# Latents scaled between the convolution taps, up-projections ahead of the second half of the convolution gate, and a narrow latent projection for the context tokens of layer 2

## The chip, the cores and the metric

The kernel runs on one core of a Trainium2 chip. TensorE (PE) multiplies matrices into PSUM, VectorE (DVE) and ScalarE (ACT) read PSUM and work on SBUF, GpSimd (POOL) and SyncE (SP) mostly issue DMAs. Each engine takes its instructions strictly in the order of its own program, and semaphores tie the five programs together. The metric is the device time of the kernel in microseconds (us), as a median over runs; lower is better.

## The reference

Two layers over 256 latent tokens and 256 context tokens of width 1024, each a mixer and a mixture of experts, all in float32. Only the mixer is touched by the change, and only the part that prepares the branches:

```python
def prepare(h, l, P, rope):
    cq, ckv, kpe, conv_in, gq, gk, gv, gate_logits = split_cols(h @ P['w_in'][l])
    q = (rms_norm(cq, P['mla_q_norm'][l]) @ P['mla_w_uq'][l]).reshape(b, n, MLA_HEADS, MLA_QK)
    kv = (rms_norm(ckv, P['mla_kv_norm'][l]) @ P['mla_w_ukv'][l]).reshape(b, n, MLA_HEADS, MLA_NOPE + MLA_V)
    # rms_norm and rotary positions of q_nope, q_pe, k_nope, k_pe, q_g, k_g
    ...
def conformer_conv(u, l, P):
    a, gt = jnp.split(u, 2, axis=-1)
    y = a * jax.nn.sigmoid(gt)
    y = depthwise_conv(y, P['conv_w'][l], P['conv_b'][l])           # 31 taps over time, 512 channels
    y = jax.nn.silu(layer_norm(y, P['conv_ln_g'][l], P['conv_ln_b'][l]))
    return y @ P['conv_w_o'][l]
def mix(...):
    ...
    merged = g[..., 0, :] * o_mla + g[..., 1, :] * o_conv + g[..., 2, :] * o_gqa
    return merged @ P['w_out'][l]
```

`cq` has 256 columns, `ckv` 128, `kpe` 32: together the 416 columns that the kernel calls the latents. In the second (last) layer the context tokens give only keys and values, so their `cq` is used by nothing.

## The kernel before

Tokens are cut into NT = 4 tiles of 128: two latent, two context. T is the number of tiles that a layer carries as queries: 4 in layer 1 (`l` = 0), 2 in layer 2 (`l` = 1). The hidden state lies transposed in `hT`, and weights stream through four slabs of 2 MB, each reloaded by SP once the product that used it last has filled its PSUM bank. The eight banks are handed out by a plan that is fixed when the program is built: `bank.plan` calls stand in the order of PE's program, and products rotate through banks 0 to 3 (`lo`) or 4 to 7 (`hi`). A product waits until its bank's former content has been read.

The order of the work is written out by hand, engine by engine. For each layer PE does, in this part:

1. `b1`, `b2`: the two halves of the convolution's input; `b0`: the latents (416 columns, four tiles); `yT`: the gated convolution input transposed, after the first tile of `b0`.
2. `b4`, `b3`: keys, values and queries of the grouped attention; `g10`: first half of the convolution gate.
3. `cT`: the scaled latents transposed; `cvb`: the convolved rows transposed; `g11`: second half of the gate; `zT`: the layer-normed rows transposed (from `ybuf`).
4. `uq`, `ukv`: the up-projections of the latents; `o1`: the output product of the convolution branch; then the attention, which interleaves the modulation products of later stages.

DVE does the 31 taps of the convolution (L1400, L1403: four instructions to a tap), then scales the latents (`cn`, L1379 to L1386), then computes the squares and sums of the grouped attention's heads (`statistics(parts_a)`), waits for their root, applies the gains and rotary positions (`gains`), layer-norms the convolved rows (L1504 to L1514), and does the same statistics and gains for the up-projected heads (`parts_b`), between which the gated convolution output is written to `merged` (L1489). ACT copies PSUM to SBUF and computes all roots, sigmoids and Silus; its program has the root of the latents' means (L1012) and the root of the first heads (L1014) ahead of the first gate half (L1021) and the copies of `cT` (L1027).

Of the kernel before, what the change touches and what calls it, by code (L numbers as in the profile page):

```python
# [13 lines left out]
P = 128  # L14
# [104 lines left out]
def backbone(nc, a, consts, out):  # L119
    with ExitStack() as ctx:  # L120
# [37 lines left out]
        headT = sb("headT", o, [2, 2, NT * P])  # L158
        htile = sb("htile", o, [2, D]); o += 2048
# [180 lines left out]
        def plan_layer(l):  # L340
# [13 lines left out]
            for c in range(4):  # L354
                bank.plan((l, "yT", c), hi)
# [10 lines left out]
            for t in range(T):  # L366
                bank.plan((l, "g", 1, 1, t), lo)
            for c in range(4):
                bank.plan((l, "zT", c), hi)
            for t in range(NT):  # L370
# [4 lines left out]
                bank.plan((l, "ukv", t, 1), lo)  # L375
            for hf in range(2):
                for t in range(T):
                    bank.plan((l, "o", 1, hf, t), hi)
# [167 lines left out]
        def _(pe):  # L546
# [56 lines left out]
            for l in range(DEPTH):  # L603
# [7 lines left out]
                def project(name, t, w, key=None):  # L611
                    sl = wait_slab(pe, l, name)
                    product(key or (l, name, t), [hT[:, k, t * P:(t + 1) * P] for k in range(KC)], [sl[:, k, 0:w] for k in range(KC)], w)
# [16 lines left out]
                for t in range(NT):  # L630
                    bank.wait_read(pe, (l, "h", t, 0))
                    bank.wait_read(pe, (l, "h", t, 1))
                    project("b0", t, W_CQKV)
                    if t:
                        continue
# [19 lines left out]
                for t in range(T):  # L655
                    project("g11", t, HALF, key=(l, "g", 1, 1, t))
                for t in range(T):
                    bank.wait_read(pe, (l, "cvb", t))
                for c in range(4):
                    transposes((l, "zT", c), [(ybuf[:, t, c * P:(c + 1) * P], t * P) for t in range(T)])  # L660

# [5 lines left out]
                for t in range(NT):  # L667
# [4 lines left out]
                    for hf in range(2):  # L672
                        product((l, "ukv", t, hf), [cT[:, 2, t * P:(t + 1) * P]], [ukv[:, hf * HALF:(hf + 1) * HALF]], HALF)

# [237 lines left out]
        def _(act):  # L912
# [21 lines left out]
            for l in range(DEPTH):  # L934
# [56 lines left out]
                copy_of((l, "b0", 0), cqkv[:, 0, :], pb((l, "b0", 0))[:, 0:W_CQKV])  # L991
# [962 lines left out]
```

## Time and profile before

| | |
|---|---|
| median of 3 runs | 1695.94 us (1693.91 to 1696.46) |
| the profiled execution's own time | 1692.18 us |
| its span | 1690.3 us |
| PE busy | 1513.1 us (90%) |
| DVE busy | 609.5 us (36%) |
| ACT busy | 346.1 us (20%) |
| mean DMA rate | 214 GB/s |
| mean granted TensorE clock | 0.95 |

A row of the timeline is a run of like instructions: its start and length in us, engine, line of the source, operation, what it writes and reads with the shape, how many, and in brackets the idle time of the engine just ahead of it with what ended that idle time. Float32 products are recorded as two matmuls each, so a product of one tile over eight chunks of K shows as x16. In 128x512, 512 is the number of columns.

### The profile page before, as it was taken

The numbers are of one execution on the slowest core, as the hardware profiler recorded it, in microseconds if no ns is written. First come the engines' busy times: TensorE is split into PE (matmuls) and PEld (weight loads), VectorE is DVE, ScalarE is ACT, GpSimd is POOL, SyncE is SP. The second block draws the span as 40 slices with busy tenths as digits, with TensorE's granted clock in tenths as the row PEclk, the third lists the DMA queues.
The fourth block names the chain that finished last, engine by engine and source line by source line (L and its number), as shares of the span: only waits on it lengthen the run. The fifth ranks groups of instructions, "written<-read, shape, count | busy, mean of one in ns | idle before, by whom it ended". The sixth has DMA issues, their size and how long they took to land.

```text
span 1690.3 us, 17635 instructions
## 1 busy us (share of the span) xinstructions
PE 1513.1 (90%) x6617; PEld 774.6 (46%) x6617; DVE 609.5 (36%) x1575; ACT 346.1 (20%) x724; POOL 106.5 (6%) x181
## 2 busy tenths in 40 slices
PE   3899799999999999469999685998899996899998
PEld 1455354567644444424443232554466444444443
DVE  1239957455411113401001016697453114212122
ACT  1111132346400011101111011223254011111111
POOL 3000000220000000310000011000300000000000
PEclk9999999899999999579999896999899997899999
DMA  9312212893104054659989983333831456799994
GB/s 328 133 64 81 100 50 97 310 371 123 45 0 149 0 218 155 234 204 394 397 338 397 398 326 126 129 139 122 313 119 33 149 213 259 268 384 395 394 392 193
DMA packets 154812, 360.93 MB, mean 214 GB/s; under 512 B 7112, under 2 KB 11584, under 8 KB 154736
## 3 DMA queue, kind: packets, MB, share of 16 engines
q1 hardware_dynamic: 139776, 318.69, 50.9%
q0 software_dynamic: 11680, 30.18, 5.0%
q10 hardware_dynamic: 3280, 11.01, 1.7%
q8 instruction: 52, 0.85, 0.2%
q14 instruction: 24, 0.20, 0.0%
HBM read 342.45 MB, written 17.40 MB: 213 GB/s over the span
## 4 chain that ended last, share of the span: by engine, by line
PE 40%; DVE 8%; DMA 4%; SPq 3%; issue 1%; ACT 0%; POOL 0%; DVEq 0%; POOLq 0%; ACTq 0%
PE bank L788 19%; PE bank L600 13%; DVE cv L1403 3%; PE bank L828 2%; PE bank L823 2%; SPq L463 2%; PE bank L578 2%; DMA slab<-in_moe_w_gate 2%; DMA slab<-in_moe_w_down 1%; PE bank L569 1%; SPq L465 1%; PE bank L757 0%; DMA y_d<-yg 0%; DVE tmp L1448 0%; PE bank L879 0%
## 5 line engine op out<-in xcount | busy, mean ns | idle before, releaser
L600 PE MATMUL bank<-slab,hT 128*128 128x512 f32 (+2 forms) x1312 | 536.2, 567 | 4.7 <-ACT hT L975 3.2
L600 PEld LDWEIGHTS bank<-slab,hT 128*128 128x128 f32 x1312 | 250.0, 191 | 278.4 <-issue 269.4
L788 PE MATMUL bank<-slab,xgT 128*64 128x512 f32 x992 | 221.1, 602 | 11.1 <-DMA slab<-in_moe_w_gate 6.5
L788 PEld LDWEIGHTS bank<-slab,xgT 128*64 128x64 f32 x992 | 80.4, 139 | 147.8 <-issue 147.8
L1403 DVE SCALAR_TENSOR_TENSOR cv<-ypad,convc,cv 128x512 f32<-128x512 f32 (+1 forms) x240 | 127.2, 611 | 0.0
L788 PE MATMUL bank<-slab,hhT 128*64 128x512 f32 x544 | 120.5, 595 | 2.4 <-DMA slab<-in_moe_w_down 1.2
L600 PE MATMUL bank<-headT 64*128 64x512 f32 (+3 forms) x192 | 92.5, 565 | 11.6 <-DVE headT L1540 8.4
L1565 DVE TENSOR_TENSOR tmp<-bank,sgt 128x512 f32<-128x512 f32 x24 | 16.6, 691 | 220.8 <-ACT sgt L1098 220.8
L569 PE MATMUL bank<-slab,sT 128*2 128x256 f32 x768 | 50.7, 423 | 28.8 <-DMA slab<-in_w_mod 25.4
L788 PEld LDWEIGHTS bank<-slab,hhT 128*64 128x64 f32 x544 | 41.9, 137 | 69.5 <-issue 66.5
L1546 DVE TENSOR_REDUCE mxs<-bank 128x1 f32<-128x512 f32 (+1 forms) x96 | 57.6, 601 | 42.1 <-PE bank L600 40.4
L923 ACT ACTIVATE probT<-bank 128x512 f32<-128x512 f32 (+1 forms) x96 | 50.5, 526 | 99.3 <-PE bank L578 99.1
L1743 DVE TENSOR_TENSOR hh<-bank,sg 128x512 f32<-128x512 f32 x11 | 7.6, 692 | 165.4 <-PE bank L788 165.4
L1076 ACT ACTIVATE prob<-bank,nmax 128x512 f32<-128x512 f32 (+1 forms) x96 | 58.9, 614 | 26.6 <-DVE nmax L1547 25.6
L578 PEld LDWEIGHTS bank<-cst,prob 128*128 128x128 f32 x320 | 37.7, 144 | 43.9 <-issue 42.3
L1098 ACT ACTIVATE sgt<-bank 128x512 f32<-128x512 f32 x24 | 14.3, 597 | 210.8 <-PE bank L600 210.7
L788 PE MATMUL bank<-spare,xgT 128*64 128x512 f32 x224 | 50.8, 606 | 4.9 <-DMA spare<-in_moe_w_up 4.9
L578 PE MATMUL bank<-cst,prob 128*128 128x128 f32 x320 | 53.9, 283 | 0.0
L1767 POOL DMA_DIRECT2D biasq<-in_b_mod x48 | 24.9, 526 | 394.2 <-DVEq L1525 393.2
L828 PE MATMUL bank<-ynear,combT 128*128 128x512 f32 x80 | 38.6, 627 | 9.3 <-DVE ynear L1280 9.3
L569 PEld LDWEIGHTS bank<-slab,sT 128*2 128x2 f32 x768 | 20.3, 92 | 55.8 <-issue 40.4
L578 PE MATMUL bank<-cst,htile 128*128 128x128 f32 x112 | 17.9, 320 | 29.5 <-DVE htile L1320 29.5
(306 smaller groups left out, 1522.6 us busy)
## 6 DMA issues: line engine op xcount, KB each, us to landing
slab<-in_moe_w_gate SPq DMA_DIRECT2D x28, 2048.0 KB, 20.6
slab<-in_moe_w_down SPq DMA_DIRECT2D x28, 2048.0 KB, 19.0
slab<-in_w_mod SPq DMA_DIRECT2D x24, 2048.0 KB, 9.0
slab<-in_moe_w_up SPq DMA_DIRECT2D x24, 2048.0 KB, 20.4
slab<-in_w_in SPq DMA_DIRECT2D x18, 2048.0 KB, 8.0
y_d<-normg POOLq DMA_DIRECT2D x1, 8192.0 KB, 29.2
slab<-in_w_out SPq DMA_DIRECT2D x4, 2048.0 KB, 10.4
spare<-in_moe_w_up SPq DMA_DIRECT2D x8, 1024.0 KB, 11.8
```

Of the source, the lines that this page charges most:

```text
L463: sp.dma_start(part[:], src[:, at:at + n, :]).then_inc(m_in[slot], 16)
L569: mm = pe.matmul(pb(key)[32 * j:32 * j + 2, 0:QUAD], sT[:, k:2 * KC:KC], halves[j // 2][:, k, j % 2 * QUAD:(j % 2 + 1) * QUAD], start=k == ...
L578: mm = pe.transpose(pb(key)[0:n, c:c + k], src, ident[0:k, 0:k])
L600: mm = pe.matmul(pb(key)[0:rows, c:c + n], lhs[k], rhs[k], start=k == 0, stop=k == len(lhs) - 1)
L788: mm = pe.matmul(out[v * CAP:(v + 1) * CAP, :], lhs[:, k, v * CAP:(v + 1) * CAP], chunk(l, slots[v], c), start=k == 0, stop=k == len(chunk ...
L823: mm = pe.matmul(X[hf][:, c * P:(c + 1) * P], htile[:, t, (4 * hf + c) * P:(4 * hf + c + 1) * P], pick[:, t, :], start=t == 0, stop=t == T ...
L828: return pe.matmul(SUMS[2 * t + hf][:], combT[:, t, :], ynear[:, hf * HALF:(hf + 1) * HALF], start=first, stop=True, skip_group_check=True)
L923: bank.read(act.activation(dst, src, ACT.Copy), key)
L1076: bank.read(act.activation(prob[:, i % 2, 0:n * P], pb(key)[:, 0:n * P], ACT.Exp, bias=nmax[:, i % 4:i % 4 + 1], scale=scale, accum_out=rs ...
L1403: ins = STT(out=acc, in0=src, scalar=convc[:, c, w:w + 1], in1=acc, op0=ALU.mult, op1=ALU.add)
L1546: step(dve.reduce_max(mxs[:, i % 4:i % 4 + 1], pb(key)[:, 0:n * P], AX))
L1767: pool.dma_start(dst, row.to_broadcast([dst.shape[0], row.shape[-1]])).then_inc(done, 16)
```

## The change

- **Latents.** DVE's scaling is cut in two: `latent_means` (two instructions) stands in front of tap 8 in layer 1 and tap 12 in layer 2, `latents` (the reciprocal and the scalings) one tap later. ACT's root of the means moves ahead of its `b4` copies.
- **Up-projections.** PE does `uq` and `ukv` ahead of `g11`; `zT` stands ahead of the last tile of `g11`. The layer-normed rows get a tile of their own, `yln`, in place of `ybuf`, because `q_tm` shares the memory of `ybuf`. ACT follows: the copies of the up-projections stand ahead of the root of the layer norm, and the root of the first heads (`first_roots`) stands between the first and the second tile of these copies.
- **Layer 2.** `yT` stands ahead of `b0`, and `b0` of the two context tiles leaves out the 256 columns of `cq` (160 columns in place of 416).

```diff
+            for c in range(4):
+                bank.plan((l, "yT", c), hi)
             for t in range(NT):
                 bank.plan((l, "b0", t), lo)
...
+                if T < NT:
+                    conv_inputs()
+                for t in range(NT):
+                    bank.wait_read(pe, (l, "h", t, 0))
+                    bank.wait_read(pe, (l, "h", t, 1))
+                    project("b0", t, W_CQKV, c0=0 if t < T else QR)
+                    if t == 0 and T == NT:
+                        conv_inputs()
...
+                for t in range(T):
+                    if t == T - 1:
+                        for v in range(T):
+                            bank.wait_read(pe, (l, "cvb", v))
+                        for c in range(4):
+                            transposes((l, "zT", c), [(yln[:, v, c * P:(c + 1) * P], v * P) for v in range(T)])
+                    project("g11", t, HALF, key=(l, "g", 1, 1, t))
...
                 ins.then_inc(s["csq"], 1)
+                act.wait_ge(s["csq"], 3)
+                act.activation(cstat[:], cstat[:], ACT.Sqrt).then_inc(s["csq"], 1)
                 for t in range(NT):
                     copy_of((l, "b4", t), gkv[:, t, :], pb((l, "b4", t))[:, 0:2 * GKV * GD])
...
+                def first_roots():
+
+                    act.wait_ge(s["st"], 1)
+                    act.activation(stat[:, :, 0:HEAD_A], stat[:, :, 0:HEAD_A], ACT.Sqrt).then_inc(s["st"], 1)
...
                 for t in range(NT):
+                    if t == 1:
+                        first_roots()
                     if t < T:
                         q2 = q_tm[:, t].rearrange("p h d -> p (h d)")
...
+                act.wait_ge(s["lnv"], 1)
+                act.activation(mv[:, 0:T, 1:2], mv[:, 0:T, 1:2], ACT.Sqrt).then_inc(s["lns"], 1)
+                for t in range(T - 1):
+                    conv_gate(1, t)
...
                 act.wait_ge(s["st"], 3)
                 act.activation(stat[:, :, HEAD_A:35], stat[:, :, HEAD_A:35], ACT.Sqrt).then_inc(s["st"], 1)
+                conv_gate(1, T - 1)
...
+                early = 8 if T == NT else 12
                 for w in range(CW):
+                    if w == early:
+                        latent_means()
+                    if w == early + 1:
+                        latents()
                     for c in range(4):
```

PE in layer 1 before, from the first gate half to the output product of the convolution (`cqkv` are the latents for `cT`, `cv` the convolved rows for `cvb`, `ybuf` the rows for `zT`, slab_51 holds `g11`, slab_52 the up-projections):

```order
L600 MATMUL bank<-slab_50,hT 128x512 x32
L578 MATMUL bank<-cst,cqkv 128x128 x12
L578 MATMUL bank<-cst,cv 128x128 x16
L600 MATMUL bank<-slab_51,hT 128x512 x32
L578 MATMUL bank<-cst,ybuf 128x128 x16
L600 MATMUL bank<-slab_52,cT 128x512 x2
L600 MATMUL bank<-slab_52,cT 128x256 x2
L600 MATMUL bank<-slab_52,cT 128x512 x4
...
L600 MATMUL bank<-slab_49,zT 128x512 x32
```

The same stretch now:

```order
L601 MATMUL bank<-slab_50,hT 128x512 x32
L579 MATMUL bank<-cst,cqkv 128x128 x12
L579 MATMUL bank<-cst,cv 128x128 x16
L601 MATMUL bank<-slab_52,cT 128x512 x2
L601 MATMUL bank<-slab_52,cT 128x256 x2
...
L601 MATMUL bank<-slab_52,cT 128x512 x2
L601 MATMUL bank<-slab_51,hT 128x512 x24
L579 MATMUL bank<-cst,yln 128x128 x16
L601 MATMUL bank<-slab_51,hT 128x512 x8
L601 MATMUL bank<-slab_49,zT 128x512 x32
```

The up-projections moved ahead of the gate half, and the transposes of the normed rows moved between its third and fourth tile.

ACT in layer 2 before, from the squares of the latents to the first copies of the up-projections (`cstat` holds the latents' means, `stat` the heads' means, `mv` the layer norm's variance, `merged` the gate, `q_tm`, `kfull` and `v_tm` the up-projected heads):

```order
L1012 ACT_TABLE_LOAD
L1012 ACTIVATE cstat<-cstat 128x8
L1014 ACTIVATE stat<-stat 128x4x11
L1021 ACT_TABLE_LOAD
L1021 ACTIVATE merged<-bank 128x512 x2
L1027 ACTIVATE cT<-bank,colg 128x256 x2
L1027 ACTIVATE cT<-bank,colg 128x512
L1029 ACT_TABLE_LOAD
L1029 ACTIVATE mv<-mv 128x2
L1021 ACT_TABLE_LOAD
L1021 ACTIVATE merged<-bank 128x512 x2
```

And now, from the root of the means to the root of the first heads:

```order
L1019 ACT_TABLE_LOAD
L1019 ACTIVATE cstat<-cstat 128x8
L929 ACTIVATE gkv<-bank 128x256 x4
L929 ACTIVATE gq<-bank 128x512 x2
L1028 ACT_TABLE_LOAD
L1028 ACTIVATE merged<-bank 128x512 x2
L1041 ACTIVATE cT<-bank,colg 128x256 x2
L1041 ACTIVATE cT<-bank,colg 128x512
...
L1033 ACT_TABLE_LOAD
L1033 ACTIVATE stat<-stat 128x4x11
```

The root of the first heads (`stat`), which followed the root of the latents' means directly, now stands behind the gate, the `cT` copies and the first tile of up-projection copies.

## Rows read from the trace of the kernel before

**Rows 1.** The page: chain that ended last, by engine; one group of weight loads.
```profile
PE 40%; DVE 8%; DMA 4%; SPq 3%; issue 1%; ACT 0%; POOL 0%; DVEq 0%; POOLq 0%; ACTq 0%
...
L600 PEld LDWEIGHTS bank<-slab,hT 128*128 128x128 f32 x1312 | 250.0, 191 | 278.4 <-issue 269.4
```

**Rows 2.** Timeline of PE in layer 1: start, length, what [idle before, releaser].
```profile
199.84 1.47 PE L578 MATMUL bank<-cst,cqkv 128*128 128x128 f32 x12
...
211.51 2.82 PE L578 MATMUL bank<-cst,cv 128*128 128x128 f32 x12 [9.76 <-ACT cT L1027]
214.13 27.72 PE L600 MATMUL bank<-slab,hT 128*128 128x512 f32 x64
...
243.43 17.35 PE L600 MATMUL bank<-slab,cT 128*128 128x512 f32 x48
260.62 20.76 PE L600 MATMUL bank<-slab,zT 128*128 128x512 f32 x48
...
289.03 0.60 PE L578 MATMUL bank<-cst,gq 128*64 128x128 f32 x4
```

**Rows 3.** Windows: stretch, busy of PE, PEld, DVE, ACT, POOL, PEclk, DMA, GB/s.
```profile
200.00:212.00 12.00, 2.24 (x20) 2.00 (x18) 11.11 (x41) 4.70 (x9) 0.00 (x0) 0.67 0.49 175
```

**Rows 4.** Timeline of DVE in layer 1.
```profile
115.85 79.59 DVE L1403 SCALAR_TENSOR_TENSOR cv<-ypad,convc,cv 128x512 f32<-128x512 f32 x120
...
198.00 0.17 DVE L1491 MEMSET stat<- 128x140 f32 x1
...
207.54 0.43 DVE L1496 RECIPROCAL stat<-stat 128x44 f32<-128x44 f32 x1 [0.31 <-ACT stat L1014]
...
228.14 2.97 DVE L1514 TENSOR_SCALAR ybuf<-bank,mv 128x512 f32<-128x512 f32 x4
248.79 0.69 DVE L1448 TENSOR_TENSOR tmp<-kfull 128x512 f32<-128x512 f32 x1 [17.69 <-ACT v_tm L1046]
```

**Rows 5.** Timeline of ACT in layer 1.
```profile
134.82 0.19 ACT L1003 ACTIVATION_READ_ACCUMULATOR junk<-cqkv 128x1 f32 x1
...
207.53 1.28 ACT L1021 ACT_TABLE_LOAD   x1
208.82 2.07 ACT L1021 ACTIVATE merged<-bank 128x512 f32<-128x512 f32 x4
```

**Rows 6.** Timeline of PE in layer 2.
```profile
1069.60 5.85 PE L600 MATMUL bank<-slab,hT 128*128 128x416 f32 x16
...
1134.21 1.04 PE L578 MATMUL bank<-cst,cqkv 128*128 128x128 f32 x8
...
1152.68 1.06 PE L578 MATMUL bank<-cst,ybuf 128*128 128x128 f32 x8 [1.29 <-DVE ybuf L1514]
1153.58 12.19 PE L600 MATMUL bank<-slab,cT 128*128 128x512 f32 x32
...
1186.39 2.07 PE L600 MATMUL bank<-headT 64*128 64x512 f32 x2 [6.23 <-DVE headT L1540]
```

**Rows 7.** Timeline of DVE in layer 2.
```profile
1076.39 1.38 DVE L1400 TENSOR_SCALAR cv<-ypad,convc 128x256 f32<-128x256 f32 x4 [6.38 <-ACT ypad L923]
...
1134.22 0.43 DVE L1496 RECIPROCAL stat<-stat 128x44 f32<-128x44 f32 x1 [0.31 <-ACT stat L1014]
...
1158.94 0.69 DVE L1448 TENSOR_TENSOR tmp<-kfull 128x512 f32<-128x512 f32 x1 [6.36 <-ACT v_tm L1046]
...
1163.23 0.69 DVE L1448 TENSOR_TENSOR tmp<-kfull 128x512 f32<-128x512 f32 x1 [0.78 <-ACT v_tm L1046]
...
1185.93 0.41 DVE L1540 COPY headT<-bank 64x256 f32<-64x256 f32 x1
```

**Rows 8.** Timeline of ACT in layer 2.
```profile
1068.09 2.06 ACT L923 ACTIVATE hT<-bank 128x512 f32<-128x512 f32 x4
...
1136.47 1.42 ACT L1027 ACTIVATE cT<-bank,colg 128x256 f32<-128x256 f32 x3
...
1158.36 0.38 ACT L1046 ACTIVATE v_tm<-bank 128x256 f32<-128x256 f32 x1
```

More of the change, by code:

```diff
@@ L609, in h_transposes, with project @@
                         transposes((l, "h", t, hf), [(htile[:, t % 2, (4 * hf + c) * P:(4 * hf + c + 1) * P], c * P) for c in range(4)])
-                def project(name, t, w, key=None):
+                def project(name, t, w, key=None, c0=0):
                     sl = wait_slab(pe, l, name)
-                    product(key or (l, name, t), [hT[:, k, t * P:(t + 1) * P] for k in range(KC)], [sl[:, k, 0:w] for k in range(KC)], w)
+                    product(key or (l, name, t), [hT[:, k, t * P:(t + 1) * P] for k in range(KC)], [sl[:, k, c0:w] for k in range(KC)], w - c0)
                 for t in range(T):
@@ L629, in _, with conv_inputs @@
                 transposes((l, "conv_cols"), [(crows[0:CW + 3, c * P:(c + 1) * P], c * (CW + 3)) for c in range(4)])
[L630 to L635, printed above, removed]
+                def conv_inputs():
                     for c in range(4):
@@ L654, in _ @@
                     transposes((l, "cvb", t), [(cv[:, c, t // LT, r:r + P], c * P) for c in range(4)])
[L655 to L660, printed above, removed]
                 sl = wait_slab(pe, l, "up")[:].rearrange("p k n -> p (k n)")
@@ L995, in _ @@
                     copy_of(key, ypad[:, c, 0:T // LT, CW // 2:CW // 2 + SEQ], pb(key)[:, 0:T * P].rearrange("p (s n) -> p s n", n=SEQ))
-                for t in range(1, NT):
-                    copy_of((l, "b0", t), cqkv[:, t, :], pb((l, "b0", t))[:, 0:W_CQKV])
+                for t in range(1 if T == NT else 0, NT):
+                    latents(t)
                 act.wait_ge(s["csq"], 1)
@@ L1027, in _ @@
                     bank.read(act.activation(cT[:, c, 0:n], pb(key)[:, 0:n], ACT.Identity, scale=colg[:, c:c + 1]), key)
-                act.wait_ge(s["lnv"], 1)
-                act.activation(mv[:, 0:T, 1:2], mv[:, 0:T, 1:2], ACT.Sqrt).then_inc(s["lns"], 1)
-                conv_gate(1)
-                for c in range(4):
-                    key = (l, "zT", c)
-                    bank.wait_full(act, key)
-                    bank.read(act.activation(zT[:, c, 0:T * P], pb(key)[:, 0:T * P], ACT.Silu, scale=convc[:, c, CW + 1:CW + 2],
-                                             bias=convc[:, c, CW + 2:CW + 3]), key)
                 for t in range(NT):
+                    if t == 1:
+                        first_roots()
                     if t < T:
@@ L1046, in _ @@
                         bank.read(act.activation(v_tm[:, t, 4 * hf * VD:4 * (hf + 1) * VD].rearrange("p (h d) -> p h d", h=4), kv[:, :, NOPE:NOPE + VD], ACT.Copy), key)
+                act.wait_ge(s["lnv"], 1)
+                act.activation(mv[:, 0:T, 1:2], mv[:, 0:T, 1:2], ACT.Sqrt).then_inc(s["lns"], 1)
+                for t in range(T - 1):
+                    conv_gate(1, t)
+                for c in range(4):
+                    key = (l, "zT", c)
+                    bank.wait_full(act, key)
+                    bank.read(act.activation(zT[:, c, 0:T * P], pb(key)[:, 0:T * P], ACT.Silu, scale=convc[:, c, CW + 1:CW + 2],
+                                             bias=convc[:, c, CW + 2:CW + 3]), key)
                 act.wait_ge(s["st"], 3)
                 act.activation(stat[:, :, HEAD_A:35], stat[:, :, HEAD_A:35], ACT.Sqrt).then_inc(s["st"], 1)
+                conv_gate(1, T - 1)
                 act.wait_ge(s["nrm"], 1)
```

39 lines of the change are left out of this document (19 added, 20 removed).

## The prediction

> **What bounds the kernel now.** I read the chain of waits first: PE carries 40% of it and DVE 8% [rows 1], so an idle time of PE costs its full length, but there are places where DVE's program is what PE waits for. Then I read PE's timeline of each layer's mixer for its gaps, and DVE's and ACT's beside it for who ends them.
>
> In layer 1, PE has one gap worth the name: 9.76 us between the first and the second group of `cvb` transposes, ended by ACT's copies of `cT` [rows 2]. ACT was not short of time. Its program has the root of the first heads ahead of these copies, and that root needs DVE's statistics, which start only at 198.00, behind the taps and the scaling of the latents [rows 4]. The table load at 207.53 and the gate at 208.82 show ACT going on from there [rows 5]. The gap has a second price: the 12 transposes behind it take 2.82 us, 12 of the same shape ahead of it 1.47 us [rows 2], and the granted clock of that stretch is 0.67, a mix of the levels 1.2 and 2.4 GHz [rows 3].
>
> In layer 2, two query tiles leave PE less work while DVE's statistics and gains hardly shrink. PE idles 6.23 us and is released by DVE's `headT` copy [rows 6]. DVE itself lost 6.36 us and 0.78 us waiting for ACT's copies of the up-projections [rows 7]. So in layer 1 the end is set by PE, in layer 2 by DVE.
>
> **Layer 1, PE.** From the start of `cT` to the end of `o1` (the `gq` transposes) it is 289.03 - 199.84 = 89.19 us [rows 2]. The change removes no work there; it reorders it, and the root no longer stands ahead of the `cT` copies.
> - The gap goes: -9.76. With it goes the slow stretch: 2.82 - 1.47 = -1.35. Sum -11.1 us, so `o1` should end at 277.9.
> - What is late next? `cvb` needs the taps. DVE now does the scaling inside them, so they end near 198.0, where the statistics start now, instead of 115.85 + 79.59 = 195.4 [rows 4], plus a stall: tap 8 comes at 115.85 + 7 x 79.59 / 30 = 134.4, ACT's squares are done at 134.82 + 0.19 [rows 5], so 0.6 us. Less the wait for the root, which the tap between the two parts hides, that gives 198.4 at most, and PE gets to `cvb` at 199.84 + 1.47 = 201.3. Free by 2.9 us. `cT`'s three copies end near 202.4 and `uq` starts near 203.2: free too. If that cover failed, each microsecond would cost one.
> - `zT` now stands behind three tiles of `g11`. PE gets there at 203.2 + 17.2 + 0.75 x 27.7 = 241.2. DVE's reciprocal of the first heads now waits for ACT, which first copies the first tile of up-projections (PE ends it at 203.2 + 17.35 / 4 = 207.5), then loads a table and takes the root: near 209.8, against 207.54 before. The normed rows, which ended at 228.14 + 2.97, end at 233.4. Free by 8 us.
> - `o1` now waits for nobody: DVE's second statistics start at 233.4 instead of 248.79 [rows 4], 15 us earlier, while `o1` moves by 11. DVE stays ahead, and the last gated tile, as before, follows PE.
>
> Bounds for layer 1: the gap alone with the slow stretch staying and 0.5 us of new waits, 9.3; nothing new and the two small bank waits inside `o1` gone as well, 11.6. I take 11.1, since all the terms are rows of this very stretch.
>
> **Layer 2, PE up to the root.** The narrow latents: a tile of 416 columns takes 5.59 us (5.85 with its fill [rows 6]). No row shows 160 columns. In proportion it is 5.59 x 160 / 416 = 2.15 us. Lower bound: the 128-column transposes at 1.47 / 12 = 0.12 us each, sixteen of them 1.96 us. Upper bound: if each matmul had to wait for its weight load, whose mean record is 191 ns [rows 1], sixteen make 3.06 us. I take 2.15, because at 512 columns the stream sets the pace, and put the upper end in the range. Two tiles save 6.9 us (5.1 to 7.3).
>
> `yT` ahead of `b0` costs PE about 0.3 us: its third group needs the bank that ACT empties with its last `hT` copy, at 1068.09 + 2.06 = 1070.15, and PE is there at 1069.60 [rows 6, 8]. It lets the taps start near 1070.7 instead of 1076.39 [rows 7]. That gain is not on the path, as the next step shows. So `cT` starts at 1134.21 - 6.9 + 0.3 = 1127.6. The taps, started 5.7 us earlier and lengthened by 2 us of scaling, are done by then (about 1121.6).
>
> ACT takes one gate tile and then 1.42 us of `cT` copies [rows 8], so `uq` starts near 1129.8. The first tile's last copy ended 5.16 us after `uq`'s start (1158.36 + 0.38 - 1153.58 [rows 6, 8]): 1134.9. Then table load 1.28 and root 0.24: DVE's reciprocal at 1136.5, against 1134.22. **That is 2.3 us later than before**, though DVE is ready near 1128.5 (1134.22 less the 5.7 us). This is a new wait of some 8 us on DVE, and behind it in DVE's queue stand all gains, the layer norm and the second statistics.
>
> The table switches of ACT are part of this. The load takes 1.28 us and the next activation starts 1.29 us after the load's start [rows 5]: a switch costs 1.29 us here. The Trainium skill (ScalarE: Activation LUTs, section What ACT_TABLE_LOAD costs) puts a switch at about 2.66 us, because a drain of 1.38 us comes with the load. By that rule the root would be another 1.4 us late and layer 2 would win 3.4 us in place of 4.8; the row speaks against it.
>
> **Layer 2, DVE to the end.** From the reciprocal on, DVE's work is the same. The two waits for up-projection copies, 6.36 and 0.78 us [rows 7], go, since PE ends all of `uq` and `ukv` near 1129.8 + 12.0 = 1141.8 and DVE comes to need them near 1155. So `headT` comes 6.36 + 0.78 - 2.3 = 4.8 us earlier, at 1181.1 instead of 1185.93.
>
> PE must not be later than that. It reaches `zT` at 1141.8 + 6.9 = 1148.7 but gets the normed rows only at 1152.68 + 2.3 = 1155.0: an idle time of 6.3 us in place of 1.29. Behind it come `zT` 1.0, one gate tile 6.9, four `o1` products 13.9, and up to 1.4 us of lowered clock, if the idle time does what the one in layer 1 did: `o1` ends between 1176.8 and 1178.2. DVE wants its last product near 1180. Free by 2 us. PE's idle time ahead of the attention shrinks from 6.23 to some 3 us; the first scores after it take 2.07 us [rows 6], and I leave that as it is.
>
> Bounds for layer 2: with the 160-column tiles at 3.06 us, another 1.8 us later, and 1.4 us for a slower switch or copy: 1.6. With the root no later than before: 7.1. I take 4.8.
>
> **The sum.** 11.1 + 4.8 = 15.9 us. Against the profiled execution, 1692.18 us, it gives 1676.3. The median of the runs shown, 1695.94, lies 3.8 us above that execution, and what is measured next will be a median: 1695.94 - 15.9 = 1680.0 us, 0.94% less. Everything behind the two mixers (modulation slabs, experts' weights, stores) is started by semaphores of work that moves along with them. SP's third modulation slab of the layer now waits for a later `g11` (250 instead of 242 in layer 1), but the attention wants it only at 280.
>
> **Rivals.**
> - *The root behind the up-projections eats layer 2.* The mechanism is in the forecast with 2.3 us; at its bounds (weight loads setting the pace of the narrow tiles, a slower way through ACT) it is 5.5, and layer 2 gives 1.6. For it: 8 us of new DVE wait, and every delay of PE's `b0` to `uq` goes into it one for one. Against it: the rows used are of the same instructions. 1695.94 - 11.1 - 1.6 = 1683.2.
> - *The gain is swallowed behind the mixers.* DMA and SP's queue hold 4% and 3% of the chain [rows 1], 118 us, in the experts' stages. If these streams started at a fixed time, an earlier mixer would only wait for them. Against it: their first loads wait for PE's last products on the slabs. All swallowed: 1696, no change.
> - *DVE is held in the middle of the taps.* The new waits of `latents` stand in front of 23 of 31 taps in layer 1. If ACT's root of the means came as late as DVE's former place for it lets ACT be, behind the four `b3` copies (near 173), DVE would stand from 138 to 173, 35 us, of which 2.9 are covered: 32 us lost, less 15.9 won, 1712 us. It decides from a stall of 19 us on; at 0.6 us it costs nothing. Against it: ACT's order has the root directly behind the squares, which end at 135.0 [rows 5].
>
> **Chances.** Forecast 68%, root eats layer 2 24%, swallowed 5%, held in the taps 3%. About 0.2% (3.4 us) is what a measurement of this kernel can tell from no change. The first two are faster, so faster 92%; the third is the same, 5%; the fourth slower, 3%. The terms' bounds give 10.9 to 18.7 us won, 1677.2 to 1685.0; the medians themselves move by about 2 us (1693.91 to 1696.46), and a little of the swallowing rival belongs in: 1674.5 to 1688.
>
> **What would show it.** In the changed profile: layer 1 has no gap of PE between `cvb` groups, `gq` transposes start near 278, the 12 transposes take 1.5 us; DVE idles 2 to 3 us ahead of its reciprocal of the first heads. In layer 2: narrow tiles near 2.15 us each, taps starting near 1070.7 less the shift of layer 1 (11 us), DVE's idle time ahead of the reciprocal near 8 us, none ahead of the second statistics, PE idle near 6 us ahead of `zT`, and `headT` 4.8 us earlier within the layer. The forecast is wrong if PE shows a new gap ahead of `cvb` in layer 1, if DVE stands between taps for more than 1 us, if the second layer's `headT` waits for PE, or if the mixers shrink and the experts' stages grow by as much.

## The result and the profile after

| | before | after |
|---|---|---|
| median (runs) | 1696.12 us (4: 1693.91 to 1696.46) | 1672.07 us (4: 1670.39 to 1675.46) |
| the profiled execution | 1692.18 us | 1672.1 us |
| its span | 1690.3 us | 1670.2 us |
| mean granted TensorE clock | 0.95 | 0.952 |

The ratio is 0.9861, with an interval from 0.9846 to 0.9877: 24.0 us less. The kernel is faster, as forecast, but the time lies under the range of 1674.5 to 1688. Both kernels ran again later: before in its own right once more (`b_again`, the normed rows in a tile of their own) and after (`a_again`), beside 17 runs of before. There it was 1692.58 for before, 1694.09 and 1673.01: 0.9882 [0.9867, 0.9896], 19.6 us.

The page of after, the chain that ended last by engine, answers [rows 1]:

```profile
PE 44%; DVE 5%; DMA 4%; SPq 2%; issue 1%; ACT 1%; POOL 0%; DVEq 0%; POOLq 0%; ACTq 0%
```

DVE's part fell from 8% to 5% and PE's rose from 40% to 44%. The shares add up to 56 or 57% because the chain reaches back only to the experts of layer 1 (727.48 us in before, 710.72 in after): they say nothing of layer 1's mixer. In layer 2's mixer the chain changed its way. Two pieces of it, before and after:

```profile
1077.77 47.50 DVE cv L1403 x120
```

```profile
1055.05 56.82 PE bank L601 x192
```

Before, it ran through DVE's taps to the root; now it runs through PE's products to the up-projections, on to ACT's copies of their first tile and only then to the root. The timeline of PE in layer 1 of after, for [rows 2]:

```profile
197.53 1.47 PE L579 MATMUL bank<-cst,cqkv 128*128 128x128 f32 x12
198.84 1.93 PE L579 MATMUL bank<-cst,cv 128*128 128x128 f32 x16
...
217.80 20.76 PE L601 MATMUL bank<-slab,hT 128*128 128x512 f32 x48
238.40 1.91 PE L579 MATMUL bank<-cst,yln 128*128 128x128 f32 x16
240.15 7.03 PE L601 MATMUL bank<-slab,hT 128*128 128x512 f32 x16
247.02 27.63 PE L601 MATMUL bank<-slab,zT 128*128 128x512 f32 x64
274.48 0.60 PE L579 MATMUL bank<-cst,gq 128*64 128x128 f32 x4
```

No idle time stands in these rows: all 16 `cvb` transposes run as one group of 1.93 us, and from `cT` to the `gq` transposes it is 274.48 - 197.53 = 76.95 us, against 89.19. DVE in the same stretch (for [rows 4]):

```profile
132.72 0.17 DVE L1397 TENSOR_SCALAR cstat<-cstat 128x4 f32<-128x4 f32 x1 [0.55 <-ACT junk L1014]
...
207.35 0.43 DVE L1520 RECIPROCAL stat<-stat 128x44 f32<-128x44 f32 x1 [2.17 <-ACT stat L1033]
...
227.92 2.96 DVE L1538 TENSOR_SCALAR yln<-bank,mv 128x512 f32<-128x512 f32 x4
```

The stall between the taps is 0.55 us (0.6 was worked out), the one ahead of the reciprocal 2.17 (2 to 3). The normed rows end at 227.92 + 2.96 = 230.9, and PE comes for them at 238.40: free by 7.5 us.

Layer 2 of after, PE (for [rows 6]):

```profile
1053.37 0.44 PE L579 MATMUL bank<-cst,crows 34*128 34x34 f32 x4
1053.73 1.32 PE L579 MATMUL bank<-cst,ybuf 128*128 128x128 f32 x8
...
1111.69 1.04 PE L579 MATMUL bank<-cst,cqkv 128*128 128x128 f32 x8
...
1114.05 12.26 PE L601 MATMUL bank<-slab,cT 128*128 128x512 f32 x32 [0.45 <-ACT cT L1041]
1126.15 7.03 PE L601 MATMUL bank<-slab,hT 128*128 128x512 f32 x16
1139.29 1.94 PE L579 MATMUL bank<-cst,yln 128*128 128x128 f32 x8 [6.11 <-DVE yln L1538]
1141.02 8.41 PE L601 MATMUL bank<-slab,hT 128*128 128x512 f32 x16
1149.27 13.90 PE L601 MATMUL bank<-slab,zT 128*128 128x512 f32 x32
...
1165.65 1.12 PE L601 MATMUL bank<-headT 64*128 64x512 f32 x2 [1.83 <-DVE headT L1564]
```

DVE in layer 2 of after (for [rows 7]), then ACT (for [rows 8]):

```profile
1054.76 1.38 DVE L1426 TENSOR_SCALAR cv<-ypad,convc 128x256 f32<-128x256 f32 x4 [0.62 <-ACT ypad L929]
...
1120.87 0.43 DVE L1520 RECIPROCAL stat<-stat 128x44 f32<-128x44 f32 x1 [8.97 <-ACT stat L1033]
...
1139.10 0.68 DVE L1472 TENSOR_TENSOR tmp<-kfull 128x512 f32<-128x512 f32 x1
...
1165.19 0.41 DVE L1564 COPY headT<-bank 64x256 f32<-64x256 f32 x1
```

```profile
1068.44 0.30 ACT L929 ACTIVATE cqkv<-bank 128x160 f32<-128x160 f32 x1 [1.66 <-PE bank L601]
1070.61 0.30 ACT L929 ACTIVATE cqkv<-bank 128x160 f32<-128x160 f32 x1 [1.87 <-PE bank L601]
...
1119.30 1.28 ACT L1033 ACT_TABLE_LOAD   x1
1120.59 0.24 ACT L1033 ACTIVATE stat<-stat 128x44 f32<-128x44 f32 x1
```

The two narrow tiles end 1070.61 - 1068.44 = 2.17 us apart (2.15 taken). DVE waits 8.97 us for the root (8 forecast), PE 6.11 for the normed rows (6.3), and DVE has no idle time left ahead of its second statistics. From the transposes of `crows` to the first scores the layer takes 1165.65 - 1053.37 = 112.28 us. Before, the first scores stand at 1186.39 [rows 6] and `crows` here:

```profile
1069.23 0.44 PE L578 MATMUL bank<-cst,crows 34*128 34x34 f32 x4
```

That is 117.16 us: 4.9 less now. The last transposes of layer 1's first attention, before and after, end the segment that is called attention 1 below:

```profile
384.44 1.94 PE L578 MATMUL bank<-cst,o_tm 128*128 128x128 f32 x16 [0.50 <-issue]
```

```profile
368.34 1.94 PE L579 MATMUL bank<-cst,o_tm 128*128 128x128 f32 x16 [0.50 <-issue]
```

**Where the 20.1 us of the two spans are.** The start up to the first `b1` product, in code that the change leaves alone, 2.3; layer 1's mixer 12.2; layer 2's 4.9; the first attention of layer 1, from its `gq` transposes to its last transposes, 95.41 to 93.86, 1.6; all the rest is 0.9 longer. The last 238.1 us of the kernel are equal to 0.02 us.

### The profile page after: what moved, and what is told of

It is laid out like the page before. It is cut to its first block, busy times and chain, and to the rows that moved or that the text cites. A ratio compares the mean times of both kernels' runs of the same rounds, so it can differ in the third digit from the quotient of the medians.

```text
span 1670.2 us, 17637 instructions
## 1 busy us (share of the span) xinstructions
PE 1507.9 (90%) x6617; PEld 773.5 (46%) x6617; DVE 608.7 (36%) x1575; ACT 348.8 (21%) x726; POOL 106.4 (6%) x181
## 4 chain that ended last, share of the span: by engine, by line
PE 44%; DVE 5%; DMA 4%; SPq 2%; issue 1%; ACT 1%; POOL 0%; DVEq 0%; POOLq 0%; ACTq 0%
PE bank L794 20%; PE bank L601 16%; PE bank L834 2%; PE bank L829 2%; PE bank L579 2%; DMA slab<-in_moe_w_gate 2%; SPq L464 2%; DMA slab<-in_moe_w_up 1%; PE bank L570 1%; SPq L466 0%; PE bank L763 0%; DMA y_d<-yg 0%; DVE hh L1767 0%; PE bank L885 0%; DMA yg<-y_d,rowY 0%
## 5 line engine op out<-in xcount | busy, mean ns | idle before, releaser
L601 PE MATMUL bank<-slab,hT 128*128 128x512 f32 (+3 forms) x1312 | 530.5, 563 | 4.7 <-ACT hT L981 3.2
## 6 DMA issues: line engine op xcount, KB each, us to landing
slab<-in_moe_w_up SPq DMA_DIRECT2D x24, 2048.0 KB, 20.1
spare<-in_moe_w_up SPq DMA_DIRECT2D x8, 1024.0 KB, 11.3
```

Source lines behind the costliest of these rows:

```text
L601: mm = pe.matmul(pb(key)[0:rows, c:c + n], lhs[k], rhs[k], start=k == 0, stop=k == len(lhs) - 1)
```

## The experiments

In the diffs below `l` is 0 for layer 1 and 1 for layer 2. Each kernel ran in rounds beside before, whose median was 1692.58 (17 runs), 1693.89 (11), 1693.48 (11) and 1694.09 us (9) in the four groups. Segments are read from the timelines of PE: *mixer 1* runs from `cT` to the `gq` transposes of layer 1, *attention 1* from there to its last transposes, *layer 2* from the transposes of `crows` to the first scores.

| kernel | median us | ratio [interval] | mixer 1 | attention 1 | layer 2 |
|---|---|---|---|---|---|
| before (profile shown) | 1696.12 | | 89.19 | 95.41 | 117.16 |
| after (profile shown) | 1672.07 | 0.9861 [0.9846, 0.9877] | 76.95 | 93.86 | 112.28 |
| b_again | 1694.09 | 1.0004 [0.9993, 1.0015] | 89.47 | 95.46 | 117.10 |
| a_again | 1673.01 | 0.9882 [0.9867, 0.9896] | 76.95 | 90.62 | 112.30 |
| l1_only | 1677.61 | 0.9908 [0.9893, 0.9922] | 76.95 | 93.86 | 117.08 |
| l2_only | 1686.90 | 0.9965 [0.9952, 0.9978] | 89.36 | 95.42 | 112.30 |
| root_move | 1682.61 | 0.9932 [0.9915, 0.9948] | 78.89 | 95.42 | 117.15 |
| root_move_banks | 1677.18 | 0.9908 [0.9889, 0.9927] | 77.94 | 90.61 | 117.16 |
| root_front1 | 1682.11 | 0.9932 [0.9918, 0.9947] | 88.72 | 93.80 | 112.35 |
| late_scale | 1672.06 | 0.9875 [0.9859, 0.989] | 76.95 | 93.86 | 112.32 |
| wide | 1678.57 | 0.9911 [0.9895, 0.9926] | 76.94 | 90.62 | 119.16 |
| scaled2 | 1673.22 | 0.988 [0.9861, 0.9898] | 76.95 | 90.63 | 111.01 |
| root_front2 | 1665.62 | 0.9837 [0.9821, 0.9853] | 76.95 | 90.62 | 107.19 |
| best2 | 1661.58 | 0.9814 [0.9801, 0.9827] | 76.95 | 90.60 | 103.70 |
| mod_later | 1669.10 | 0.9854 [0.9836, 0.9871] | 76.95 | 89.10 | 112.35 |
| root_move_mod | 1677.77 | 0.991 [0.9896, 0.9925] | 78.91 | 89.10 | 117.16 |
| best3 | 1661.68 | 0.9814 [0.9801, 0.9828] | 76.95 | 89.09 | 103.71 |

**The two kernels again, and each layer's part alone.** `l1_only` has the new code with `if l == 0` around every edit, `l2_only` with `if l == 1`.

> The kernel before once more (the normed rows written to their own tile, nothing else changed). The trace of after shows the two mixers 12.2 and 5.0 us shorter, 17.2 in all, while the medians differ by 24.0. Theory A, the rest is spread between executions (the start of the program was 2.3 us shorter in the profile of after, though nothing is changed there): this kernel differs from the kernel before by under 1.5 us in the mean, and its single executions spread over some 4 us. Theory B, the rest belongs to the change: the same here, so this run only gives the spread that both are to be read against.

> The changed kernel once more, in paired rounds. Theory A (the 6.8 us beyond the two mixers are spread between executions): 17 to 20 us below the kernel before. Theory B (the change also shortens other stages, by PE's clock or by an earlier start of DMAs): again 23 to 25 us below, and its profile shows the start of the program and the stages between the mixers shorter than those of the repeated kernel before by the missing 6 to 7 us.

> The change in layer 1 alone; layer 2 keeps the order, the widths and the place of the scaling of before. The sum of the prediction: 11.1 us below the kernel before, by the trace of after 12.2. Theory A: 11 to 13 us. Theory B, where layer 1 carries the rest: 16 to 19 us. A rival says that the layers are not independent (slabs that layer 1 frees earlier): then layer 1 alone and layer 2 alone don't add up to the whole.

> The change in layer 2 alone; layer 1 as before. The sum of the prediction: 4.8 us below the kernel before, by the trace of after 5.0. Theory A: 4 to 6 us. Theory B, where layer 2 carries the rest: 10 to 12 us. If the root behind the up-projections cost what its bounds allow, 1.6 us.

Mixer 1 repeats to a hundredth of a microsecond in the new order and to 0.3 in the old one (89.19 to 89.47). By the shared runs of before, layer 1 brings 15.0 us and layer 2 5.7: together 20.7, against 19.6 for `a_again`, so the two parts add up. `b_again` lies within 1.5 us of before, but its executions spread over 7.5 us (1689.85 to 1697.36), more than the 4 expected, so a difference of a microsecond or two between two medians decides nothing here. Layer 2's part is the forecast's 4.8 within that spread. Layer 1's 15.0 lies between the ranges of both theories (11 to 13 and 16 to 19), 4 us above the 11.1 forecast for its mixer; 1.1 of that stand in the mixer and 1.6 in attention 1 of its profile, the rest is within the spread.

**One instruction of layer 1.** `root_move` is before with only this, in layer 1 alone (in short):

```diff
-                first_roots()
                 conv_gate(0)
                 for c in range(3):
                     (copy of cT)
+                first_roots()
```

> The kernel before with one move: in layer 1, ACT takes the root of the first heads behind the copies of cT, not ahead of the first gate half. Nothing else (taps, scaling, up-projections, layer 2) changes. Theory A, the gap of PE in layer 1 is this root's alone: the mixer of layer 1 is 10 to 11.5 us shorter, nearly the whole 12.5 us of the change, since cT's latents were already scaled at 198. Rival: scaling inside the taps or the up-projections ahead of the gate half are needed for it, because zT and the second statistics come late: then 3 to 6 us. The first attention of layer 1 took 95.4 us in three profiles of kernels without the change in layer 1 and 93.9, 90.6, 93.9 us in three with it, by a stretch of lowered clock of 10, 7, 0 and 7 us. If that stretch hangs on the idle time of PE ahead of it in the mixer, it is short here as well; if on the moment at which the attention starts, it may be anything.

The gap of 9.76 us is gone; mixer 1 falls by 10.3 us and the kernel by 11.3. From `cT` to behind `cvb` PE is 11.2 us faster (14.29 to 3.08), but it now waits for the normed rows ahead of `zT`, which it did not before, and 0.9 of the 11.2 are lost there. The two waits for a bank in the output product stay as they were. PE of `root_move`, layer 1:

```profile
230.80 1.94 PE L589 MATMUL bank<-cst,yln 128*128 128x128 f32 x16 [0.81 <-DVE yln L1578]
...
270.74 3.67 PE L611 MATMUL bank<-slab,zT 128*128 128x512 f32 x8 [0.21 <-DVE merged L1553]
274.67 3.67 PE L611 MATMUL bank<-slab,zT 128*128 128x512 f32 x8 [0.26 <-DVE merged L1553]
...
288.47 0.80 PE L611 MATMUL bank<-headT 64*128 64x256 f32 x2 [1.37 <-ACT prob L1131]
...
296.06 5.12 PE L580 MATMUL bank<-slab,sT 128*2 128x256 f32 x64
```

Attention 1 stays at 95.42 us though the 9.76 us gap is gone, so that gap did not decide it. In it a modulation product of 64 matmuls (`slab,sT`) takes 5.12 us where others take 3.64. The windows show why. Columns as in [rows 3]; each stretch begins some 10 us behind the `gq` transposes. Before:

```profile
299.00:311.00 12.00, 11.68 (x75) 6.90 (x79) 2.61 (x9) 3.23 (x11) 2.78 (x6) 0.57 0.80 295
```

After:

```profile
284.00:296.00 12.00, 11.22 (x91) 5.98 (x92) 3.03 (x11) 3.68 (x11) 3.23 (x7) 0.72 0.86 317
```

And `a_again`, the same program as after:

```profile
289.00:301.00 12.00, 11.99 (x114) 7.34 (x114) 5.88 (x22) 4.53 (x14) 4.29 (x9) 1.00 1.02 363
```

A granted clock of 0.57 is a stretch mostly at 1.2 GHz, some 10 us long; 0.72 is one of 7 us; 1.00 is none. They cost 4.8, 3.2 and 0 us (95.4, 93.9 and 90.6). PE is busy for over 11 of 12 us in each. In stretches of 2 us the clock of before is 0.66 right behind the 1.37 us idle time described below (299 to 301); in after it still stands at 1.00 there (284 to 286) and falls in the next one.

**What sets the lowered clock off.** `root_move_banks` is `root_move` with one line of the plan, so that the two bank waits go; `root_front1` is after with the root back ahead of the gate in layer 1, which brings the gap back (10.03 us) but not the bank waits.

```diff
-                    bank.plan((l, "o", 1, hf, t), hi)
+                    bank.plan((l, "o", 1, hf, t), lo if hf and l == 0 else hi)
```

> The kernel before with two edits in layer 1: the root of the first heads behind the copies of cT (as in root_move), and the second half of the convolution's output product planned on banks 0 to 3, so that PE no longer stands 0.21 and 0.26 us for a bank in front of the attention. Theory A, the two short waits ahead of the attention (with what PE did before them) set off the stretch of lowered clock in the first attention of layer 1: it shortens from 95.4 us to 90.6 to 93.9, and the kernel comes 0.5 + 1.6 to 4.8 us under root_move (1682.6), at 1677.5 to 1680.5. Theory B, the order of the gate half and the up-projections decides it, by where DVE and PE stand when the modulation products come: the attention stays at 95.4 us, the clock falls as in root_move, and the kernel takes 1682 to 1683.

> The kernel after with one edit in layer 1: the root of the first heads is back ahead of the first gate half, as before, so the 9.8 us gap of PE between the cvb groups comes back while the up-projections still stand ahead of the second gate half. All theories expect the mixer segment near 88 us in place of 76.95, since the root alone makes the gap. For the first attention: Theory A (gap history alone sets the lowered clock, the gap is what makes it long) 95.4 us, kernel near 1672.5 + 11 + 1.6 to 4.8 = 1685 to 1688. Theory B (the order of the gate half and the up-projections decides) 90.6 or 93.9 us, kernel near 1683.5.

Theory A of the first text holds for `root_move_banks`: attention 1 at 90.61 us, clock 1.00, and the kernel 5.4 us under `root_move`. The new order of gate and up-projections is thus not needed for a full clock. For `root_front1` theory A of its text falls: 93.80 us in spite of the gap. So the four kernels with the two bank waits at the end of the output product (before, `b_again`, `l2_only`, `root_move`) all have the long stretch, and the ten executions without them have 7 us (4 times) or none (6 times), the same kernel both. Two idle times of PE in the attention itself are common to all fourteen: 0.73 us ahead of its first scores and 1.36 or 1.37 us, ended by ACT's `prob`, some 10 us in. The last three kernels move the modulation products of layer 1 one unit later, so that one lies where the second idle time was:

```diff
-                if kind == "gqa" and i % QT[l] == 1 and i // QT[l] < len(MODS[l]):
+                if kind == "gqa" and i % QT[l] == (2 if l == 0 else 1) and i // QT[l] < len(MODS[l]):
                     yield MODS[l][i // QT[l]], "mod"
```

> The kernel after with one edit: in layer 1 each modulation product stands one score unit later in the first attention (behind the second score product of its head in place of ahead of it), in plan and programs alike. Theory A, the attention's own early idle times of PE (0.73 and 1.37 us) set off the lowered clock: with the product moved, the softmax of the first units gets 3.6 us of other PE work at another place, the 1.37 us idle time goes or shrinks, the stretch of 1.2 GHz is absent, and the attention takes 89.3 to 90.6 us instead of 93.9 or 90.6; the kernel 1669 to 1671. Theory B, the stretch hangs on the time at which PE gets there and the load around it, not on these idle times: 90.6 to 95.4 us as the execution falls, and the kernel 1671 to 1674. Rival C: the move makes new idle times of PE, one for each head, and the attention grows by 8 times 0.5 to 1 us: 1676 to 1680.

> root_move (the kernel before with layer 1's first-heads root behind the copies of cT, 1682.6 us) with the same move of the modulation products. Here the two bank waits ahead of the attention (0.21 and 0.26 us) remain. Theory A: the attention falls from 95.4 to 89.3 to 90.6 us, the kernel to 1677 to 1678. Theory B: what lies ahead of the attention decides, so it stays at 95.4 us and the kernel at 1682 to 1683. Rival C as for mod_later: 4 to 8 us slower.

> best2 (1661.6 us) with the same move of the modulation products in layer 1. Its attention took 90.6 us in the profiled execution, without lowered clock. Theory A: 0 to 1.4 us less, 1660.2 to 1661.6. Theory B: the same, 1661.6. Rival C: 1665 to 1670.

PE of `mod_later`, and the window of `root_move_mod`:

```profile
276.50 1.95 PE L611 MATMUL bank<-headT 64*128 64x512 f32 x4 [0.73 <-DVE headT L1604]
278.38 3.64 PE L580 MATMUL bank<-slab,sT 128*2 128x256 f32 x64
281.94 0.70 PE L611 MATMUL bank<-headT 64*128 64x256 f32 x2
```

```profile
288.00:300.00 12.00, 12.00 (x115) 7.33 (x114) 6.60 (x21) 4.92 (x13) 4.10 (x8) 1.00 1.01 359
```

The 1.37 us idle time is gone and so is the lowered clock, also in `root_move_mod`, where the bank waits (0.22 and 0.25 us) are still there: 89.10 us in place of 95.42, and the kernel 4.8 us faster than `root_move`. Both came out as theory A says. The weight lies on `root_move_mod`: with the bank waits, the stretch had come in all four profiles, and without them it had been absent in six of ten even with the idle time there, so `mod_later` and `best3` alone could be chance. One profile of each kernel with the edit was taken, and the edit also puts the 64 matmuls of the modulation product at another place; that the idle time and not this place decides is the likely reading, not shown by itself. As far as these runs go: with the idle time and the bank waits ahead of it, the stretch came in four of four executions, with the idle time alone in four of ten, with the idle time filled in none of three. What tells the four of the ten from the other six was not found. `best3` wins 1.5 us in attention 1 and has it no more at the start of the experts of layer 1, where PE waits for the gathered rows; its median is `best2`'s, as both its theories allowed.

**The scaling inside the taps.** `late_scale` is after with `latent_means` and `latents` behind the taps in both layers; the rest of the change stays. `scaled2` keeps in layer 2 the narrow tiles, `yT` first and the scaling in the taps, but has before's order of gate, up-projections and root.

> The kernel after with the scaling of the latents back behind the taps in both layers; the up-projections' place, the narrow tiles, yT first and the roots' places stay. Theory A: the scaling inside the taps is worth nothing by itself, since ACT's cT copies waited for the root and not for the scaling: 1672 to 1673.5, same segments. Theory B: it feeds the gain, since the latents are ready 50 us earlier: 2 to 5 us slower, with PE waiting ahead of cT in layer 1 (where the taps end 195.4 and the scaling 198.0 against cT at 199.8) or in layer 2.

> The changed kernel, with layer 2 in the order of before behind the taps (root of the first heads in front, both tiles of the second gate half and zT ahead of the up-projections); the narrow tiles, yT ahead of b0 and the scaling inside the taps stay in both layers. Theory A, in layer 2 the up-projections' move is paid for by the root behind them and brings nothing in sum: as fast as after or up to 3 us faster. Rival, the move is what removes DVE's waits for the copies (6.36 and 0.78 us) and without it layer 2 is 4 to 7 us slower than after.

`late_scale` is after to within 0.1 us in both mixers and in its median. In the order of after, the scaling in the middle of the taps, the first thing that the change does, gives nothing by itself; nor does it cost anything, since DVE does the same work. `scaled2` takes 1.3 us less than after in layer 2 (111.01), so moving the up-projections and the root cost 1.3 us there. The first attention of layer 2 behind it gives that back: 65.0 us in `scaled2`, 63.2 and 63.5 in after and `a_again`. (It takes 64.9 to 65.4 us in six of the seven profiles with before's order in layer 2 and 63.2 in the seventh, before's own; with after's order it takes 61.3 to 63.5 in all seven.) The medians are equal, 1673.22 and 1673.01: in layer 2 the place of the up-projections with the root behind their first tile is worth nothing that these runs can tell from zero.

What `scaled2` gains over before, 6.15 us, comes by DVE. Its chain runs through the taps, as before's does, and the reciprocal of the first heads shows it:

```profile
1110.81 0.43 DVE L1560 RECIPROCAL stat<-stat 128x44 f32<-128x44 f32 x1 [0.31 <-ACT stat L1054]
```

That is 58.85 us behind `crows` (1051.96), against 64.99 in before: 6.14 earlier, of which 5.8 are the earlier start of the taps (1.39 us behind `crows` in place of 7.16). So in this order `yT` ahead of `b0` carries the gain, and the narrow tiles are what lets PE keep up. No run leaves `yT` where it was, so the two are not measured apart here.

**The narrow latents.** `wide` is after with 416 columns for the context tiles of layer 2.

> The changed kernel, with the context tiles' latents 416 columns wide in layer 2 again. Theory A: PE reaches cT 6.6 us later, and since the root of the first heads stands behind the up-projections, DVE gets it 6.6 us later too: the layer loses 6 to 7 us against after, which is more than layer 2 gained in all. Rival, layer 2 is DVE's and the narrow tiles were hidden: under 1 us.

119.16 us in layer 2, 6.9 more than after, which is the 6.9 worked out for the two tiles (the kernel takes 5.6 us more than `a_again`). And 2.0 more than before: without the narrow tiles the new order makes this segment longer. In the median it can't be told from no change of layer 2 (1678.57 us against 1677.61 for `l1_only`).

**The root of layer 2.** `root_front2` is after with `first_roots()` ahead of the first gate half in layer 2. `best2` has in layer 2 the copies of `cT` ahead of that gate half as well (in short, for `best2`).

```diff
+                if l == 1:
+                    first_roots()
+                    (copies of cT)
                 for t in range(T):
                     conv_gate(0, t)
```

> The changed kernel, with one move: in layer 2, ACT takes the root of the first heads ahead of the first gate half (as before the change), not behind the first tile of up-projection copies. DVE idles 8.97 us ahead of its reciprocal there in the profile of after. Theory A, this wait is on the path of layer 2: the reciprocal comes 8.7 us earlier, cT's copies some 2 us later, and the scores of layer 2 start 6 to 7.5 us earlier than in after; 26 to 28 us below the kernel before. Rival, PE would set the end of layer 2's mixer then and gives only what its own idle time of 6.11 us ahead of zT holds less the 2 us: 3 to 4 us. Rival, nothing hangs on it: 0.

> The kernel after with two edits in layer 2 alone: the root of the first heads ahead of the first gate half (as in root_front2, 1665.6) and, new, ACT's three copies of cT ahead of its two gate tiles. In root_front2 PE stood 1.84 and 0.49 us for the copies of cT. If PE's order is what sets the end there, 2.0 to 2.3 us more are won: 1663.3 to 1663.6. Rival: DVE sets the end in layer 2, its headT comes from the first heads' reciprocal, which doesn't move, and PE only waits longer behind: 1665.6, no change.

DVE gets its root early: the reciprocal of `root_front2` starts at 1111.39 with 0.31 us of idle time in place of 8.97. PE of `root_front2`, layer 2:

```profile
1114.17 0.66 PE L589 MATMUL bank<-cst,cv 128*128 128x128 f32 x4 [1.84 <-ACT cT L1068]
1115.32 3.65 PE L611 MATMUL bank<-slab,cT 128*128 128x512 f32 x4 [0.49 <-ACT cT L1068]
...
1159.73 1.12 PE L611 MATMUL bank<-headT 64*128 64x512 f32 x2 [1.45 <-DVE headT L1604]
```

Layer 2 falls by 5.1 us to 107.19, less than the 6 to 7.5 expected, while the kernel is 28.3 us under before, a little more than the 26 to 28 expected. PE now waits for the copies of `cT`, and the clock falls behind these waits: it is 0.65 from 1116 to 1120, and the 32 matmuls of the up-projections take 13.96 us in place of 12.26. With `best2` the two waits for `cT` go as well, 103.70: 3.5 more, and the medians say 4.0, against the 2.0 to 2.3 expected. The expectation counted the waits alone; `best2` also takes the up-projections in 12.27 us, the clock at 1.00. `best2` is the fastest of all, at 1661.58 us (0.9814 [0.9801, 0.9827]), 32 us under before and about 10 to 11 under after. PE of `best2`, layer 2:

```profile
1111.23 1.04 PE L589 MATMUL bank<-cst,cv 128*128 128x128 f32 x8
1112.45 5.82 PE L611 MATMUL bank<-slab,cT 128*128 128x512 f32 x15 [0.18 <-issue]
...
1155.74 1.51 PE L611 MATMUL bank<-headT 64*128 64x512 f32 x2 [2.02 <-DVE headT L1606]
```

## Why the prediction came out as it did

**What was right.** The sign and the mechanism inside both mixers were right. In layer 1 the gap and the slow transposes behind it went and nothing took their place; `root_move` shows that the root's place does it. In layer 2 the root came late, DVE stood 8.97 us for it, and what was won against that was larger. `wide` shows the 4.9 as 6.9 from the narrow tiles less 2.0 for the rest of the new order, and `root_front2` shows the root as the reason of that loss (-5.1 with the root in front). Counted from `crows` the reciprocal came 2.5 us later than before (67.50 against 64.99), where 2.3 were forecast: the first rival was at work inside the forecast at the price given, and its worse end (layer 2 worth 1.6) did not come. PE's idle time ahead of layer 2's first scores was 1.83 us and not some 3, in the main because the lowered clock behind the 6.11 us cost 2.3 us (1.94 for 1.04 in the transposes, 8.41 for 7.03 in the gate tile) and not up to 1.4; DVE's `headT` still came last. Of the gain 0.9 us are lost outside the two mixers, the start and attention 1; the rival that all is swallowed there did not come. DVE was held 0.55 us in the taps.

The first step of the forecast read [rows 1] as shares of the whole kernel. The chain there begins at 727.48 us, so it was no evidence for layer 1; that an idle time of PE costs its full length there is shown by the segments of `root_move`.

**The steps that failed.** The forecast of 1680.0 was 7.9 us above the measured 1672.07. Of these, 3.8 are the base, treated below. From the profiled 1692.18 us the forecast gave 1676.3; the profile of after has 1672.1. Of these 4.2 us:

- *"Everything behind the two mixers ... moves along with them"*: 1.6 us in this pair of profiles. This term was put at nothing. The attention right behind mixer 1 did not only move, its lowered clock shortened from 10 to 7 us; in `a_again` it was absent, which is 4.8 us. The forecast had looked at the clock within the mixer [rows 3] and not behind it, where before's granted clock of 0.57 stood to be read.
- *"Sum -11.1 us"* in layer 1: 1.1 us too little. The two terms in it were right: up to the end of `cvb` after is 11.2 us faster. The term missing is the two bank waits in the output product, which the forecast gave 0.5 us in its upper bound and nothing in its sum. They went, and the product shrank from 289.03 - 260.62 = 28.41 us to 274.48 - 247.02 = 27.46: 0.95. Their idle times are 0.46 of it; the other 0.48 is that each group of eight matmuls behind a wait takes 3.67 us, against 27.46 / 8 = 3.43 in the unbroken stream. The last 0.1 is spread over the rest. That `root_move_banks` has 11.2 as well (89.19 - 77.94) is a coincidence of size: it wins the same 11.2 and 0.95 and loses 0.9 at `zT`.
- The start of the kernel was 2.3 us shorter in after's execution. In the other executions profiled, in code that all kernels share, it ends between 45.0 us (`late_scale`) and 48.3 us (`a_again`, the same program as after): chance.
- The rest takes 0.8 off: 0.1 more is won in layer 2, and 0.9 is lost elsewhere.

**The base.** The forecast was set against 1695.94, a median of three runs, on the ground that what is measured next is a median too. The 48 later runs of before have group medians from 1692.6 to 1694.1. The base was some 2 to 3 us high against these, while the runs of after beside it were as low as later: that is the difference between 24.0 us in the first comparison and 19.6 to 21.4 in the later ones of this program and of `late_scale`. The range ended at 1674.5, and its low side held only the mixers' own bounds. No term for the clock behind them was in it.

**Parts that are worth nothing or less.** The forecast's sum treated the change of layer 1 as one. The runs split it: the root's place 10.3 us net of the new wait for the normed rows, the bank waits 0.95, that wait 0.9, which the up-projections' and `zT`'s new places cover, the scaling in the taps 0. With `root_move_banks` (1677.18) two edited places do what the whole of layer 1's change does (`l1_only`, 1677.61), within the spread. In layer 2 the place of the root that helps layer 1 costs 5.1 us: it takes the chain off the taps and puts the root behind PE's products, the up-projections and their copies. In `root_front2` and `best2` the chain is back on the taps, and there the early start that `yT` gives them counts, which the forecast had called "not on the path" for after.

## What to carry to other kernels

In front of an engine's queue, look for the small instruction that waits longest: one 0.24 us root held three copies and PE for 9.8 us, and its move alone was about half of the gain. The same move can be wrong in the next layer, where another engine sets the end, so its place is to be asked for each layer and tried both ways. Look also at where the chain that ended last begins, before its shares are read as the whole kernel's. And read the granted clock behind the stretch that changes as well as in it: in these runs a short idle time of PE most likely decided over several microseconds further on.

## What the runs showed of the hardware

- The granted clock fell to 1.2 GHz for 7 to 10 us behind an idle time of PE of 1.37 us, at once or within some 2 us, in eight of fourteen executions, though PE was busy for over 11 of the 12 us shown. With that idle time filled it stayed at 2.4 GHz in all three kernels. I had expected such a fall only behind idle times of 6 to 10 us, as in the mixers, where it was there too: behind the 6.11 us in layer 2 of after, 16 matmuls of 512 columns take 8.41 us in place of 7.03.
- Two waits of 0.21 and 0.25 us for a bank cost 0.95 us together: the output product takes 28.41 us with them and 27.46 without.
- The table switch of ACT between the last copy and the root took 1.28 us, with the root 1.29 us behind the load's start, as in the trace of before. The last copy ends at 1119.28 and the load starts at 1119.30. The Trainium skill (ScalarE: Activation LUTs, section What ACT_TABLE_LOAD costs) adds a drain to the load; no drain stands beside it in these rows.
